# Moving the top-k parts and the convolution taps within two transformer blocks' attention stages

**Trace summary.** One profiled execution on the slowest core, in us unless ns is written; L12 is line 12 of the kernel. 1 busy time (PEld: TensorE's weight loads), 2 busy tenths in 40 slices (PEclk: granted clock), 3 DMA queues, 4 the chain that ended last, 5 costly groups with the idle time before them and its releaser, 6 DMA issues. The chain is left out here.

```text
span 1626.9 us, 31577 instructions
## 1 busy us (share of the span) xinstructions
PE 1548.7 (95%) x12768; PEld 1475.9 (91%) x12768; DVE 1144.9 (70%) x2162; ACT 827.6 (51%) x1509; POOL 58.1 (4%) x60
## 2 busy tenths in 40 slices
PE   6999999999999998999999998999999799999997
PEld 4888899999998988999999998999899798998997
DVE  5656556887545565578986777887877678777874
ACT  3553544655435535456665564555444654644453
POOL 1000002000010000020001010000000100000000
PEclk8999999999999999999999999999999899999999
DMA  9754355666576342364554543343345342543430
GB/s 393 268 182 157 151 215 205 233 238 242 220 289 280 141 172 79 108 229 156 182 182 181 207 156 130 130 178 134 132 154 194 143 152 100 190 153 127 163 130 26
DMA packets 42047, 288.87 MB, mean 178 GB/s; under 512 B 4624, under 2 KB 6672, under 8 KB 7472
## 3 DMA queue, kind: packets, MB, share of 16 engines
q1 hardware_dynamic: 38880, 280.83, 46.8%
q10 hardware_dynamic: 3024, 6.03, 1.0%
HBM read 284.75 MB, written 2.10 MB: 176 GB/s over the span
## 5 line engine op out<-in xcount | busy, mean ns | idle before, releaser
L1944 DVE TENSOR_TENSOR w_lo<-ring,w_hi 128x1024 fp32r<-128x1024 f32 x436 | 527.0, 1230 | 273.4 <-ACT w_hi L1595 271.9
L1302 PE MATMUL bank<-h_hi,w_hi 128*128 128x256 f32 x2256 | 637.7, 290 | 8.8 <-ACT h_hi L1660 3.7
L1303 PE MATMUL bank<-h_hi,w_lo 128*128 128x256 f32 x2256 | 627.1, 285 | 0.0
L1308 PE MATMUL bank<-h_lo,w_hi 128*128 128x256 f32 x2256 | 579.7, 285 | 0.0
L1595 ACT ACTIVATE w_hi<-ring 128x1024 fp32r<-128x1024 f32 x436 | 447.7, 1053 | 115.3 <-PE bank L1308 115.0
L1302 PEld LDWEIGHTS bank<-h_hi,w_hi 128*128 128x128 f32 x2256 | 438.6, 194 | 22.5 <-issue 16.6
L1303 PEld LDWEIGHTS bank<-h_hi,w_lo 128*128 128x128 f32 x2256 | 438.8, 194 | 0.5 <-issue 0.5
L1308 PEld LDWEIGHTS bank<-h_lo,w_hi 128*128 128x128 f32 x2256 | 410.0, 194 | 0.3 <-DVE h_lo L1949 0.2
L1302 PE MATMUL bank<-a_hi,w_hi 128*128 128x256 f32 x352 | 99.3, 282 | 0.0
L1303 PE MATMUL bank<-a_hi,w_lo 128*128 128x256 f32 x352 | 98.3, 279 | 0.0
L1308 PE MATMUL bank<-a_lo,w_hi 128*128 128x256 f32 x352 | 98.2, 279 | 0.0
(11 more groups left out here) (334 smaller groups left out, 2383.1 us busy)
## 6 DMA issues: line engine op xcount, KB each, us to landing
ring<-weights SPq DMA_DIRECT2D x266, 1024.0 KB, 4.8
pos_bias<-scratch ACTq DMA_DIRECT2D x4, 512.0 KB, 5.8
x<-x_t ACTq DMA_DIRECT2D x1, 1024.0 KB, 6.0
scratch<-line ACTq DMA_DIRECT2D x1, 1024.0 KB, 8.2
mem_x<-mem_t ACTq DMA_DIRECT2D x1, 1024.0 KB, 6.6
out_t<-x SPq DMA_DIRECT2D x2, 512.0 KB, 2.6
co<-const SPq DMA_DIRECT2D x1, 462.0 KB, 6.5
levels_f<-levels ACTq DMA_DIRECT2D x1, 448.0 KB, 13.5
```

The lines of the kernel that those rows point to most:

```text
L1302: pe.matmul(to, WH[:, b % SPLIT, o, :], hi[:, k, :], start=(i == 0), stop=False)
L1303: pe.matmul(to, WL[:, b % SPLIT, o, :], hi[:, k, :], start=False, stop=False)
L1308: last = pe.matmul(to, WH[:, b % SPLIT, o, :], lo[:, k, :], start=False, stop=(i == n - 1))
L1944: ve.tensor_tensor(WL[:, b % SPLIT], ring_half(b), WH[:, b % SPLIT].bitcast(F32), ALU.subtract).then_inc(w_lo_v, 1)
```

**Timings so far.**

| | us |
|---|---|
| median of three runs | 1628.18 |
| lowest and highest | 1625.87, 1628.64 |
| the profiled execution, by the same clock | 1628.64 |
| its span, first to last instruction | 1626.9 |
| PE busy | 1548.7 (95%) |
| DVE busy | 1144.9 (70%) |
| ACT busy | 827.6 (51%) |
| mean granted TensorE clock | 0.978 of full |

**Reference program.**

```
score = sum over heads of w * relu(q_idx . k_idx); top_val, top_idx = top_k(score, 64)
o_a = softmax(q_a . k_a[top_idx]) v_a[top_idx];   o_b = softmax(q_f . k_f + decay) v_f
x = x + g1 * (sigmoid(gate_a) * (o_a @ w_a) + sigmoid(gate_b) * (o_b @ w_b)) @ w_out
```

**Patch.** The change moves steps in the list and nothing else; the instructions are the same ones in the same number. It makes the file nine lines shorter, so every line of the engines' part has a number that is 9 lower after the change.

In the first block, `choosing` puts the gate linear ahead of its top-k part, and the parts are spread over later places: for t = 0 parts 0 to 4 now end before the first "pv" of the fox attention, and for t = 1 parts 0 and 1 stand within `att_out(f1)`, part 2 behind it, parts 3 and 4 behind `att_turn(f0)`. PE's list in the first block stays the same.

In the second block, the logits of `a0` stand directly behind the `mq` linears (before: behind one `ca` linear), the first convolution step stands behind the logits of `a1`, every filled place has a convolution step (before: every second one), and the two steps ahead of "cfin" are gone from there.

```diff
@@ -414,17 +414,16 @@
         def choosing():
+            gate()
             choose()
-            gate()
+        f0 = att("fox", l, 0, 8, P, 0, qk, v_taken, [choosing, gate, choosing, None])
+        f1 = att("fox", l, 1, 8, 2 * P, 1, qk, v_taken, [choosing, gate, choosing, None])
+        att_out(f0, [choosing, gate])
+        s0 = att("sparse", l, 0, 8, P, 0, turned_a, ev[:2])
+        att_out(f1, [choosing, choosing])
         choose()
-        f0 = att("fox", l, 0, 8, P, 0, qk, v_taken, [choosing, choosing, choosing, None])
-        f1 = att("fox", l, 1, 8, 2 * P, 1, qk, v_taken, [choosing, choosing, choosing, None])
-        choose()
-        att_out(f0, [choosing, gate])
+        ots = [att_turn(f0, 4)]
         choose(len(chosen))
-        s0 = att("sparse", l, 0, 8, P, 0, turned_a, ev[:2])
-        att_out(f1, [gate, gate])
-        ots = [att_turn(f0, 4)]
         s1 = att("sparse", l, 1, 8, 2 * P, 1, turned_a, ev[:2])
@@ -585,31 +584,24 @@
-        def filled(f, first):
+        def filled(f):
             def both():
-                if first:
-                    conv()
+                conv()
                 f()
             return both
         mq = [st.ps for st in p.together([fm("p2", t["mq"][j], what="mq", j=j, l=l, src="h") for j in range(2)])]
-        cau = [fm("p2", t["ca"][0], what="ca", j=0, l=l, src="h").ps]
         a0 = att("mem", l, 0, 4, S, 0, mq + kv_taken[l], kv_taken[l])
-        cau.append(fm("p2", t["ca"][1], what="ca", j=1, l=l, src="h").ps)
+        cau = [fm("p2", t["ca"][j], what="ca", j=j, l=l, src="h").ps for j in range(2)]
         for j in range(2):
             fm("cb", t["cb"][j], j=j, l=l, a=cau[j])
+        aq = [fm("p2", t["aq"][j], what="aq", j=j, l=l, src="h").ps for j in range(2)]
+        a1 = att("mem", l, 1, 4, S, 1, mq, [])
         conv()
-        aq = []
-        for j in range(2):
-            aq.append(fm("p2", t["aq"][j], what="aq", j=j, l=l, src="h").ps)
+        ak = [fm("p2", t["ak"][j], what="ak", j=j, l=l, src="h").ps for j in range(2)]
+        av = token_tiles(t["av"], 1, what="av", l=l, src="h")
         conv()
-        a1 = att("mem", l, 1, 4, S, 1, mq, [])
...
-        conv(2)
         p.add("cfin", l=l)
```

More of the change, by code:

```diff
@@ L594, in plan2 @@
         mq = [st.ps for st in p.together([fm("p2", t["mq"][j], what="mq", j=j, l=l, src="h") for j in range(2)])]
-        cau = [fm("p2", t["ca"][0], what="ca", j=0, l=l, src="h").ps]
         a0 = att("mem", l, 0, 4, S, 0, mq + kv_taken[l], kv_taken[l])
-        cau.append(fm("p2", t["ca"][1], what="ca", j=1, l=l, src="h").ps)
+        cau = [fm("p2", t["ca"][j], what="ca", j=j, l=l, src="h").ps for j in range(2)]
         for j in range(2):
             fm("cb", t["cb"][j], j=j, l=l, a=cau[j])
+        aq = [fm("p2", t["aq"][j], what="aq", j=j, l=l, src="h").ps for j in range(2)]
+        a1 = att("mem", l, 1, 4, S, 1, mq, [])
         conv()
-        aq = []
-        for j in range(2):
-            aq.append(fm("p2", t["aq"][j], what="aq", j=j, l=l, src="h").ps)
+        ak = [fm("p2", t["ak"][j], what="ak", j=j, l=l, src="h").ps for j in range(2)]
+        av = token_tiles(t["av"], 1, what="av", l=l, src="h")
         conv()
-        a1 = att("mem", l, 1, 4, S, 1, mq, [])
[L606 to L610, removed]
         scs = []
-        fills = [filled(lambda c=c, j=j: scs.append(fm("p2", t[c][j], what=c, j=j, l=l, src="h")), j == 0)
+        fills = [filled(lambda c=c, j=j: scs.append(fm("p2", t[c][j], what=c, j=j, l=l, src="h")))
                  for c in ("sb", "sc") for j in range(2)]
@@ L623, in plan2 @@
         svu = []
-        att_out(w0, [filled(lambda j=j: svu.append(fm("sv", t["sv"][j], j=j, l=l, after=[scu[j].ps]).ps), j == 0)
+        att_out(w0, [filled(lambda j=j: svu.append(fm("sv", t["sv"][j], j=j, l=l, after=[scu[j].ps]).ps))
                      for j in range(2)])
```

**Outcome.** Change in run time: +1.5%.

The changed kernel takes 1656.28 us (median of 4 runs, 1652.59 to 1657.47), the kernel before 1628.41: a ratio of 1.0153, 95% interval 1.0131 to 1.0177. It is slower by 1.3 to 1.8%, and 1655 was predicted. The profiled execution of the changed kernel took 1650.54 us (span 1648.7), 21.8 us more in the span than before. I take the steps apart in this one, and come back to the 5.7 us between it and the median.

What follows compares the result with a forecast made beforehand. PE, 95% busy, was taken as the bound, so time could come only from its idle time and TensorE's clock. 6.7 + 7.9 + 2 x 3.3 + 5.2 = 26.4 us over 1628.64 gave 1655; range 1641 to 1667.

Steps and rivals of the forecast that it cites:

- the row of DVE: First block, layer 0: gapless DVE work from a `w_lo` to the first sparse copy, 17.4 us; PE's "pv" 6.7 us later.
- The exchange at the fox attention: First block: a new "pv" wait at t = 0 replaces the old waits of 1.85 and 2.16 us; counted at nothing.
- Layer 1: First block: the same 17.4 us of DVE work makes PE's first sparse "pv" 7.9 us later.
- The second block: Each layer: 2.8 us by the first mem "pv", 1.7 at `mq_t` included, 0.3 per later `o_tm`; 3.3 us taken.
- The clock: One more half-clock stretch of TensorE in each layer of both blocks, four at 1.3 us: 5.2 us, bounds 0 to 10.4.
- Rival 1: First block: DVE's added work falls into its idle time, only the gain is left: 7.5 us faster, 1621; chance 0.07.
- Rival 2: Second block stays as it is, its wait made up and convolution steps filling gaps: 17.2 us left, 1646; chance 0.17.
- rival 3: Whole kernel: no change, 1628.6 us, if PE alone, its list the same length, set the time; chance 0.04.
- Rival 4: Fox attention's new wait comes on top (2.4, some 3 us), clock falls twice per place: at most 1666; chance 0.12.
- the first sparse wait: Sign, each sparse attention: PE's first `probs_t` wait some 5 us, longest of its kind, behind some 17 us of gapless DVE.
- The wait of the gate linear: Sign, first block: PE waits 1 to 2 us for a bank at the gate linear ahead of the first sparse "pv".
- The new wait of the fox attention: Sign, first block: a wait of 2 to 4 us some 8 us ahead of each vanished wait (175.53 and 630.35).

Runs made afterwards that it cites:

- second_only: The kernel before with only the second block's part of the change: 1636.1 us, ratio 1.0038.
- conv_ahead: The kernel before with two convolution steps per second-block layer moved from behind the window logits to the `ak` linears: 1635.0 us, ratio 1.0032.
- mask_late: The kernel before with the last top-k part for t = 1 moved behind the fox attention's first transposes for t = 1: 1620.7 us, ratio 0.9957.
- conv_later: The kernel before with three convolution steps per second-block layer moved to the end of the stage: 1624.4 us, ratio 0.9966.
- cover: The first block's part of the change alone, with one gate linear per layer moved ahead of the first sparse "pv": 1641.0 us, ratio 1.0076.
- mq_only: The kernel before with the mem attention's logits moved ahead of the first `ca` linear in each second-block layer: 1632.9 us, ratio 1.0015.
- both: The kernel before with mask_late's and conv_later's edits, and top-k part 2 for t = 1 also moved later: 1621.5 us, ratio 0.9945.
- best2: The kernel before with mask_late's and conv_later's edits and nothing else: 1615.3 us, ratio 0.9923.

**Why the prediction held, and where it missed.**

The offset of the changed kernel against the one before was read at the same event of both traces. It grew by 10.0 us over layer 0 of the first block (from 0.40 us at its first logits to 10.37 behind it), by 6.6 over layer 1 (10.13 to 16.73), by 3.1 over layer 0 of the second block (15.25 to 18.38), by 3.9 over layer 1 (16.88 to 20.76), and between these stages it fell by 1.8 in all. That is the 21.8 us.

- *Layer 0, the row of DVE.* Predicted 6.7 us at the first sparse "pv"; it was 200.01 - 191.73 = 8.28, less the 0.40 with which the stage began: 7.9. Over the stage 10.0 us came together; the 2.1 behind the "pv" are the clock's. The row took 18.06 instead of 17.42 us (0.25 more from the first copy to its `w_lo` and 0.26 more in part 4, with the holes of 0.16 and 0.17 in them, and little things elsewhere), and it began at 181.80 instead of 180.84.
- *The exchange at the fox attention was not quite nothing.* In the waits it was 0.6 us in layer 0 (2.42 for 1.85) and 0.3 in layer 1 (3.87 for 0.93 + 0.50 + 2.16). In the place where the row of DVE begins it was 0.56 us (181.80 - 180.84 - 0.40) and, in layer 1, 1.13 (a row start of 646.93 against 635.67, less 10.13). The sum had zero; with the longer row this is the whole of what the two rows were off at their first "pv".
- *Layer 1.* Predicted 7.9, and by the first sparse "pv" the stage had lost 664.94 - 645.36 - 10.13 = 9.45. Of this some came back, and this is the step that failed: I had said that nothing hides the loss and it stays. Behind that "pv" the kernel before waits 1.93 us for another copy, one of the 13 waits of the earlier trace rows, and the changed one, late as it is, only 0.59. The two lines, the kernel before first:

```profile
652.06 1.97 PE L1472 MATMUL sums<-v_a,probs_t 128*128 128x64 f32 x8 [1.93 <-DVE probs_t L2227]
```

```profile
671.64 1.14 PE L1463 MATMUL sums<-v_a,probs_t 128*128 128x64 f32 x8 [0.59 <-DVE probs_t L2218]
```

  And behind its wait the kernel before is busy for 6.2 us at half clock, the changed one for 4.0 behind its long one, which gives back some 0.8 (an estimate, by the 0.38 us lost for each us at half of the earlier trace rows). Over the stage 6.6 us are left.
- *The second block.* Predicted 3.3 us a layer; PE's waits in the stage went from 5.6 to 8.5 and 8.0 us, so 2.9 and 2.4. The 1.7 us at `mq_t` was right (1.73). At the first mem "pv" the wait grew by 1.05 us, as worked out; of the two `o_tm` waits that were to grow by 0.3, one grew by 0.25 in layer 0 and both did in layer 1, and the last `probs_t` wait of 0.2 went.
- *The clock.* Predicted 5.2 us, one more stretch of 1.3 us in each of four places. Behind 60 us PE's busy time grew by 6.5 us in the profiled execution, nearly all of it in these places, but not evenly. In layer 0 of the first block the clock is at half for 6.9 us from the end of the fox attention's wait, and for 6.9 us around the end of the long one. Most of these two stretches (columns as above):

```profile
170.60:177.30 6.70, 6.70 (x38) 6.36 (x38) 4.06 (x21) 1.59 (x9) 0.00 (x0) 0.50 0.74 290
...
200.10:204.60 4.50, 4.50 (x22) 4.50 (x23) 0.00 (x0) 4.50 (x18) 0.00 (x0) 0.50 0.02 4
```

  PE is busy for 11.6 of the 13.8 us, where it had 3.4 us at half before. That is some 3.1 us (an estimate, by 0.38 for each us at half). In layer 1 it is 10.6 us against 9.6, some 0.4, and in each layer of the second block one stretch of 3.4 us more, 1.3.
- *The two terms together.* The sum had 21.2 us for waits and 5.2 for the clock; the profiled execution has 15.3 and 6.5 behind 60 us. In the stages PE's waits grew by 6.7, 6.1, 2.8 and 2.3 us, and behind the second block's stage two waits of about 1 us for `sig` went, each where the clock had been at half for longer just ahead. Held against that execution, 1655 was thus 4.5 us too high, by a term for the waits that was too large. The median run is 5.7 us slower than the profiled one, and that brought the result up to the forecast. It is the clock's doing as far as can be seen: 21 executions of the changed kernel took 1647.8 to 1658.1 us, their median 1653.9, and a straight line through them is 1.1 us slower for each 0.001 that the mean clock is lower; the four timed ones had 0.971 down to 0.967. There is no trace of them, so where their clock fell isn't shown. The 1655 is near 1656.3 in part because the term for the waits was too large and the one for the clock too small, and that is luck.
- *The rivals.* Rival 1 (slack) fell with the row of 18.06 us against its limit of 10.3. Rival 2 (a neutral second block) fell with second_only, rival 3 with the result. Rival 4 was partly true: its extra wait is there, 0.9 us in both layers instead of 5.4, and in layer 0 of the first block the clock cost more than two of its stretches. For rival 3 I had weighed a rule of the Trainium skill (Perfetto Trace Analysis, Identifying the Most-Contended Engine), to optimise first the engine with the highest occupancy, which for TensorE is judged by the share of its weight loads (91% here). That share fell to 90%, and PE's fell from 95 to 94%, while the time rose, and what it waited for was the engine at 70%.

Of the signs that I had named, the first sparse wait of some 5 us (5.45), the row of DVE ahead of it, the `probs_t` total of about 25 us (24.6) and 1.7 us for `mq_t` (1.73) are there. The wait of the gate linear was to be 1 to 2 us and is 0.71 in layer 0 and 1.5 in layer 1. The new wait of the fox attention, which was to stand some 8 us ahead of the old one, is 9 us ahead in layer 0 and 15 in layer 1, where 0.2 us of the old one are left.

**What to carry over.**

When one engine is 95% busy and others are at 70% and 50%, a change of order can win or lose time where the 70% engine has its work in one piece ahead of a copy that the first one needs. Sum up that piece, from the last thing it waits for to the copy. Taking 2.75 us out of such a row took away 4.2 us of waits, and putting steps into idle time ahead of a row (conv_ahead) made a wait of 3.14 us out of one of 0.84. Then sum up what comes back behind it: in layer 1 of the first block nearly a third of the loss did. Ask of each moved step whether an idle stretch lies behind it before the next hand-over (mask_late, conv_later), not whether one lies ahead. And when a wait is there anyway, the first engine's own later work can be put in (cover).

**What the runs showed of the hardware.**

The clock differs from one execution to the next where the program doesn't. In the kernel before and in mask_late nothing is different up to 160 us, and PE is busy throughout in both. The stretch from 140 to 156 us of the kernel before, and under it the same of mask_late (us, busy and instructions by engine, granted clock, DMA):

```profile
140.00:156.00 16.00, 16.00 (x130) 13.83 (x133) 10.54 (x41) 6.41 (x23) 0.00 (x0) 1.00 0.41 160
```

```profile
140.00:156.00 16.00, 16.00 (x89) 14.24 (x88) 7.31 (x31) 4.91 (x19) 0.00 (x0) 0.61 0.42 165
```

89 matmuls instead of 130 in the same time, some 5 us lost, with the clock at its lower level (1.2 GHz) for most of it and no wait of PE there. Of the thirteen traces eight have this stretch at a clock of 0.61 to 0.67 and five at 0.99 or 1.00; what was edited does not sort them, as mq_only has it and second_only doesn't, and both differ from the kernel before only behind 950 us. What decides it is not shown. The Trainium skill (TensorE: Matmul & The Clock Gate, Part 1) says of a kernel's start that the number of matmuls at the low clock varies between runs of one kernel. In these rows it varies 140 us into the kernel. Of the traces of "both" and best2 the first has this stretch at 0.61 and the second at 1.00, which is most of the 7.0 us between their busy times. The runs of mask_late, which is one program, lie between 1616.3 us at a mean clock of 0.985 and 1631.6 at 0.973. A change of 0.2% in such a kernel needs both PE's idle time from a trace and many timed runs; the profiled time alone would have called mask_late no gain (span 1627.1 against 1626.9).
